# Hybrid decoder trunk on Trainium2: the gated output of tiles 5 to 15 turned by DMA, the norm weight folded into the output weights, and the gated output computed ahead of the state update

### Which function is being tuned?

```python
def gla_mixer(h, s0, w_in, w_a_up, b_a_up, g_onorm, w_out):
    q, k, v, gate, a_low = split(h @ w_in)
    ...
    o, s_new = gla_chunked(q, k, v, log_a, s0, chunk)      # state carried from chunk to chunk
    o = rmsnorm(o, g_onorm)                                # over the 256 values of each head
    o = o.reshape(bsz, t, GLA_VW) * jax.nn.silu(gate)
    return o @ w_out, s_new

def trunk(x, ...):          # layer 0: gla_mixer, layer 1: a chunked gated MLP, then a final rmsnorm
    x = x + gla_mixer(rmsnorm(x, g0), ...)
    x = x + cmlp_mixer(rmsnorm(x, g1), ...)
    return rmsnorm(x, norm_final), ...
```

### What was edited?

For tiles 5 to 15 the eight PE transposes and the DVE copy out of PSUM are replaced by one DMA with transpose, issued by SyncE (SP) once `og` is complete; the `out` products of these tiles wait for it. The norm weight is multiplied into the output weights in SBUF once, by 16 DVE instructions in the start-up (`scale_out`), so the remaining copies out of PSUM are plain ones. In stages 5 to 16 DVE computes `og` ahead of the state update `gla_P`.

```diff
--- before.py
+++ after.py
@@ -19,6 +19,7 @@
 TOTAL = 207360
 NPRO = 4
 NFU = 5
+TD0, TD1 = 5, 16
 NDIR = 4
 NX = 5
 NSA = 7
@@ -276,6 +277,10 @@
     def ogT(t):
         return ogT_more[t - 2] if t in (2, 3) else ogT_main
 
+    def ogT_turns(t):
+
+        return t if t < TD0 else t - (TD1 - TD0)
+
     def one_tenant(t):
 
         return 1 if t == 4 else t - 1
@@ -289,7 +294,7 @@
     def sm(c, n=1):
         return smalls[:, c:c + n]
 
-    GON8, DUMMY, ONE_AP, EPS_AP = sm(80, 8), sm(92), sm(93), sm(94)
+    DUMMY, ONE_AP, EPS_AP = sm(92), sm(93), sm(94)
     SSQ4, LNV4, RS4 = [sm(8, 4), sm(12, 4)], [sm(16, 4), sm(20, 4)], [sm(24, 4), sm(28, 4)]
     SSQ4S, LNV4S, RS4S = sm(32, 4), sm(36, 4), sm(40, 4)
     MV, VLN, VRS = [sm(50, 2), sm(52, 2)], [sm(54), sm(55)], [sm(56), sm(57)]
@@ -328,6 +333,7 @@
     dummy_act = sem("dummy_act")
     o_pe, S_pe, P_dve, Sbf_dve, Sbf_pro = [sem(n) for n in ("o_pe", "S_pe", "P_dve", "Sbf_dve", "Sbf_pro")]
     rs4_act, og_dve, ogT_pe, ogT_dve = sem("rs4_act"), sem("og_dve"), sem("ogT_pe"), sem("ogT_dve")
+    ogT_dma, wO_dve = sem("ogT_dma"), [sem("wO0_dve"), sem("wO1_dve")]
     out_pe, x1_dve = [sem("out0_pe"), sem("out1_pe")], [sem("x10_dve"), sem("x11_dve")]
     elast_dve, kdT_dve, Sbf_act, Ss_pe, Ss_dve, oS_pe, oTs_act = [sem(n) for n in (
         "elast_dve", "kdT_dve", "Sbf_act", "Ss_pe", "Ss_dve", "oS_pe", "oTs_act")]
@@ -376,7 +382,7 @@
             "sc": lambda: (sc_dve, turn(t)),
             "o": lambda: (og_dve, 4 * c + 2 * j + 2),
             "S": lambda: (P_dve, 4 * c + 2 * j + 2),
-            "ogT": lambda: (ogT_dve, t),
+            "ogT": lambda: (ogT_dve, ogT_turns(t)),
             "out": lambda: (x1_dve[j], t),
             "Ss": lambda: (Ss_dve, 4 * t + 2 * j + 2),
             "oTs": lambda: (oTs_act, t + 1),
@@ -641,8 +647,11 @@
         def gla_out(t, j):
             ps = fresh(pe, "out", (t, j))
             if t == 1:
-                pe.wait_ge(wO_in[j], 64)
-            pe.wait_ge(ogT_dve, t)
+                pe.wait_ge(wO_dve[j], 1)
+            if TD0 <= t < TD1:
+                pe.wait_ge(ogT_dma, 16 * (t - TD0 + 1))
+            else:
+                pe.wait_ge(ogT_dve, ogT_turns(t))
             project_T(ps, ogT(t), w_out_A, j * 512).then_inc(out_pe[j], 1)
 
         def sample_state(bq):
@@ -835,7 +844,8 @@
             if s == S1:
                 sample_o()
             gla_g(s, 0)
-            gla_ogT(s - 1)
+            if s - 1 < TD0:
+                gla_ogT(s - 1)
             gla_g(s, 1)
             if S0 <= s < S1:
                 sample_state(2 * (s - S0))
@@ -935,6 +945,12 @@
                 sp.wait_ge(Sb_out[bq % NSB], 16 * (bq // NSB))
             sp.dma_start(out=st_slots[bq % NSB], in_=st_d[bq]).then_inc(Sb_in[bq % NSB], 16)
 
+        def turn_og(t):
+            sp.wait_ge(og_dve, 4 * t)
+            sp.wait_ge(out_pe[0], t - 1)
+            sp.wait_ge(out_pe[1], t - 1)
+            sp.dma_start(out=ogT(t), in_=og[:, :], transpose=True).then_inc(ogT_dma, 16)
+
         def store_S(bq):
             sp.wait_ge(Ss_dve, 4 * bq + 4)
             sp.dma_start(out=sts_d[bq], in_=st_slots[bq % NSB]).then_inc(Sb_out[bq % NSB], 16)
@@ -970,6 +986,8 @@
         load_S(3)
         for s in range(5, NT):
             keep_x1(s - 2)
+            if TD0 <= s - 1 < TD1:
+                turn_og(s - 1)
             u = 2 * (s - S0)
             if S0 < s < S1 and u - 1 + NSB < 16:
                 load_S(u - 1 + NSB)
@@ -1344,8 +1362,6 @@
             dve.wait_ge(vec_in, 16)
             dve.tensor_scalar(out=ngq[:, 0:8], in0=vecT[:, 0:8], scalar1=float(DK ** -0.5), scalar2=None,
                               op0=ALU.mult).then_inc(init_dve, 1)
-            dve.tensor_copy(out=GON8.rearrange("p (a b) -> p a b", b=2),
-                            in_=vecT[:, 16:18].unsqueeze(1).to_broadcast([128, 4, 2])).then_inc(init_dve, 1)
             dve.tensor_scalar(out=lnbK[:, 0:8], in0=vecT[:, 18:26], scalar1=float(D), scalar2=None,
                               op0=ALU.mult).then_inc(init_dve, 1)
 
@@ -1369,7 +1385,7 @@
 
         def setup_C(i):
             dve.wait_ge(wsum_pe, i + 1)
-            dve.wait_ge(init_dve, 3)
+            dve.wait_ge(init_dve, 2)
             if i == 0:
                 dve.wait_ge(bs_in, 16)
             for k in range(8):
@@ -1510,7 +1526,9 @@
         def gla_og(t):
             c = t - 1
             dve.wait_ge(rs4_act, 3 * c + 3)
-            if c > 0:
+            if TD0 <= c < TD1:
+                dve.wait_ge(ogT_dma, 16 * (c - TD0 + 1))
+            elif c > 0:
                 dve.wait_ge(ogT_pe, c)
             dve.wait_ge(g_act[0], t + 1)
             dve.wait_ge(g_act[1], t + 1)
@@ -1519,17 +1537,21 @@
                                          scalar=RS4[t % 2][:, h:h + 1], in1=sg_buf(t)[:, hsl(h)], op0=ALU.mult,
                                          op1=ALU.mult).then_inc(og_dve, 1)
 
+        def scale_out(j):
+            dve.wait_ge(wO_in[j], 64)
+            for k in range(8):
+                done = dve.tensor_scalar(out=w_out_A[:, k, half(j)], in0=w_out_A[:, k, half(j)],
+                                         scalar1=vecT[:, 16 + k % 2:17 + k % 2], scalar2=None, op0=ALU.mult)
+            done.then_inc(wO_dve[j], 1)
+
         def gla_ogT(t):
-            dve.wait_ge(ogT_pe, t)
+            dve.wait_ge(ogT_pe, ogT_turns(t))
             if t in (2, 3):
                 dve.wait_ge(enc_act, nth_k(t - 2) + 1)
             if t >= 4:
                 dve.wait_ge(out_pe[0], one_tenant(t))
                 dve.wait_ge(out_pe[1], one_tenant(t))
-            if t == 1:
-                dve.wait_ge(init_dve, 3)
-            dve.tensor_tensor(out=ogT(t), in0=chunks(banks_bf[bk("ogT", t)][:, 0:1024]),
-                              in1=GON8.unsqueeze(2).to_broadcast([128, 8, 128]), op=ALU.mult).then_inc(ogT_dve, 1)
+            dve.tensor_copy(out=flat(ogT(t)), in_=banks_bf[bk("ogT", t)][:, 0:1024]).then_inc(ogT_dve, 1)
 
         def gla_x1(t, j):
             dve.wait_ge(out_pe[j], t)
@@ -1554,8 +1576,7 @@
 
         def sample_ogT():
             dve.wait_ge(ogTs_pe, 1)
-            dve.tensor_tensor(out=ogT_s, in0=chunks(banks_bf[bk("ogTs", 0)][:, 0:1024]),
-                              in1=GON8.unsqueeze(2).to_broadcast([128, 8, 128]), op=ALU.mult).then_inc(ogTs_dve, 1)
+            dve.tensor_copy(out=flat(ogT_s), in_=banks_bf[bk("ogTs", 0)][:, 0:1024]).then_inc(ogTs_dve, 1)
 
         def sample_x1(j):
             dve.wait_ge(outs_pe, j + 1)
@@ -1704,12 +1725,14 @@
         gla_kN(1)
         gla_scT(1)
         gla_ke(2)
+        scale_out(0)
         gla_P(1)
         gla_kN(2)
         gla_alow(4)
         gla_ke(3)
         gla_scT(2)
         gla_og(1)
+        scale_out(1)
         gla_P(2)
         gla_kN(3)
         gla_scT(3)
@@ -1735,11 +1758,12 @@
         for s in range(5, NT):
             gla_x1(3 if s == 5 else s - 2, 1)
             gla_alow_turned(s)
+            gla_og(s - 1)
             gla_P(s - 1)
-            gla_og(s - 1)
             gla_scan(s)
             gla_Sbf(s - 1)
-            gla_ogT(s - 1)
+            if s - 1 < TD0:
+                gla_ogT(s - 1)
             if S0 <= s < S1:
                 sample_state(2 * (s - S0))
             if s == S1:
```

### Where does the old version spend its time?

The page is one execution under the profiler, slowest core; times in us unless marked ns, Lnnn a source line. Parts: engine busy times, 40 slices in busy tenths (PEclk is TensorE's granted clock), DMA queues, the critical chain, the costliest instruction groups (busy, mean ns, idle before and its releaser), DMA issues.

```text
span 593.1 us, 20248 instructions; the slowest of 8 cores (591.7 to 593.2 us)
## 1 busy us (share of the span) xinstructions
PE 572.9 (97%) x7432; PEld 471.0 (79%) x7468; DVE 443.0 (75%) x983; ACT 338.6 (57%) x695; POOL 213.3 (36%) x242
## 2 busy tenths in 40 slices
PE   6899999999999999999999999999999999999995
PEld 4546887777887777887787888888888888888885
DVE  3584786888789888876668977777777777777764
ACT  3586673876667866665665245555555555555442
POOL 1002601412333213332344345444544444444332
PEclk9799999999999999999999999999999999999999
DMA  7999904666777876336657630222211112111012
GB/s 230 327 319 268 197 8 143 179 205 164 181 217 228 198 202 180 142 109 111 127 104 151 153 144 38 73 71 72 75 67 66 61 64 75 68 69 64 28 62 72
DMA packets 26433, 78.85 MB, mean 133 GB/s; under 512 B 2977, under 2 KB 5665, under 8 KB 26338
## 3 DMA queue, kind: packets, MB, share of 16 engines
q1 hardware_dynamic: 18864, 66.60, 33.3%
q0 software_dynamic: 6784, 10.49, 13.1%
q10 hardware_dynamic: 690, 0.48, 0.3%
HBM read 61.30 MB, written 26.74 MB: 148 GB/s over the span
## 4 chain that ended last, share of the span: by engine, by line
PE 92%; DMA 2%; DVE 2%; issue 1%; ACT 1%; SPq 1%; DVEq 0%; ACTq 0%
PE ps L467 50%; PE ps L460 22%; PE ps L554 7%; DMA main<-x 2%; PE ps L525 1%; PE ps L721 1%; PE ps L620 1%; PE ps L630 1%; PE ps L638 1%; PE ps L623 1%; PE ps L656 1%; PE ps L664 1%; PE ps L519 1%; PE ps L597 1%; PE ps L605 1%
## 5 line engine op out<-in xcount | busy, mean ns | idle before, releaser
L467 PE MATMUL ps<-main 128*128 128x128 bf16 x5440 | 319.4, 219 | 0.3
L467 PEld LDWEIGHTS ps<-main 128*128 128x128 bf16 x5440 | 309.5, 98 | 5.7 <-issue 1.0
L460 PE MATMUL ps<-main 128*128 128x512 bf16 x600 | 139.9, 381 | 4.9 <-DVE main L1332 1.8
L460 PEld LDWEIGHTS ps<-main 128*128 128x128 bf16 x624 | 59.2, 98 | 66.6 <-issue 5.9
L1176 ACT ACT_TABLE_LOAD x16 | 20.5, 1283 | 118.7 <-DVE main L1571 118.7
L1838 POOL TENSOR_TENSOR main<-main 128x1024 bf16<-128x1024 f32 x13 | 30.6, 2356 | 149.2 <-ACT main L1059 149.2
L1865 POOL TENSOR_TENSOR main<-main 128x512 f32<-128x512 f32 x15 | 19.1, 1272 | 104.9 <-ACT main L1192 104.9
L1127 ACT ACTIVATE main<-ps 128x256 bf16<-128x256 f32 x64 | 23.6, 384 | 54.0 <-PE ps L623 54.0
L554 PE MATMUL ps<-main 128*128 128x272 bf16 (+2 forms) x276 | 45.6, 307 | 0.6
L1828 POOL TENSOR_TENSOR main<-main 128x512 f32<-128x512 f32 x30 | 38.1, 1269 | 22.0 <-ACT main L1049 22.0
L1567 DVE BATCH_NORM_STATS2 main<-ps 128x6 f32<-128x512 f32 x34 | 23.6, 698 | 29.8 <-PE ps L460 29.8
(11 more groups left out here) (155 smaller groups left out, 823.9 us busy)
## 6 DMA issues: line engine op xcount, KB each, us to landing
main<-w_gla SPq DMA_DIRECT2D x24, 512.0 KB, 11.6
main<-x SPq DMA_DIRECT2D x17, 512.0 KB, 4.8
main<-st SPq DMA_DIRECT2D x16, 512.0 KB, 9.7
x_kept<-main SPq DMA_DIRECT2D x16, 512.0 KB, 8.9
sts<-main SPq DMA_DIRECT2D x16, 512.0 KB, 3.7
main<-w_cmlp POOLq DMA_DIRECT2D x32, 256.0 KB, 9.0
main<-x_kept SPq DMA_DIRECT2D x16, 512.0 KB, 4.1
y<-main SPq DMA_DIRECT2D x15, 512.0 KB, 3.0
```

The costliest lines, as they stand in the source:

```text
L460: done = pe.matmul(ps[:, 0:512], lhsT=hT[:, kt, :], rhs=w3[:, kt, c0:c0 + 512], start=(kt == 0), stop=(kt == 7))
L467: done = pe.matmul(ps[:, col(r)], lhsT=w3[:, kt, c0 + r * 128:c0 + r * 128 + 128], rhs=hT[:, kt, :], start=(kt == 0), stop=(kt == 7))
```

### How long did it take before?

| | |
|---|---|
| time, median of 3 runs | 595.35 us (595.25 to 595.65) |
| the profiled execution's own time | 594.91 us |
| its span on the slowest core (core 5) | 593.2 us |
| spans of the eight cores | 591.7 to 593.2 us |
| PE busy | 572.9 us, 97% |
| DVE busy | 443.0 us, 75% |
| ACT busy | 338.6 us, 57% |
| POOL busy | 213.3 us, 36% |
| chain that ended last | PE 92%, DMA 2%, DVE 2%, issue 1%, ACT 1% |

### What was expected?

The prediction took PE, busy without a gap in stages 5 to 16, as the chain. Its terms, -4.8 + 10.8 + 2.5 + 0.5 = +9.0 us, gave 604.3 us, range 597 to 615.

### Faster or slower?

Run time went up by 3.1%.

The changed kernel takes 614.08 us (median of 4 runs, 613.46 to 614.58) against 595.3 us of the kernel before: ratio 1.031, 95% interval 1.0297 to 1.0323, 18.8 us slower. The forecast was 604.3 us with 597 to 615 us as its range: the direction and the mechanism held, the size was half. Some executions of these kernels, the one before among them, took 7 to 16% longer at a lower granted clock on one half of the chip; all times here are medians without them.

What follows compares the result with a forecast made beforehand.

Steps and rivals of the forecast that it cites:

- transposes off PE, waits for the turned tile included: Tiles 5 to 15: transposes leaving PE's chain give back 4.8 us; a tail of late stages adds 0.5 us.
- gated output ahead of the state update: Stages 5 to 16: the 1.65 us gated output delays the state update, so PE waits for a PSUM bank, +10.8 us.
- scalings in the start-up: Start-up: eight scalings of 128x512 stand ahead of the first state copy, on the chain; +2.5 us, more if weights land late.
- 0.44 us of transposes per stage comes back on PE: Between the first two gate products in the chain lie 0.44 us; 11 stages give back 4.8 us.
- the first gate product takes the first S bank: After eight products from o to the last v piece take all eight banks, the first gate product gets the first S bank.
- this wait is 0.9 us in each of 12 stages: PE's wait for half the state update, ending near 198.5, is about 0.85 us, with the restart 0.9; 10.8 us in all.
- the turned tile lands just in time: Transposing DMA, queued behind the kept tile issued at 193.6, lands near 204 to 206; output product starts about 206.7; 0.5 us added.

### Why the direction was right and the size was half

The main cause of the 18.8 us is the order on VectorE, which now computes the gated output ahead of the state update. Swapping the two in the kernel before, and nothing else, costs 17.6 us (613.10 against 595.47). It acts through PSUM banks: TensorE's first gate product is given the bank that the state update has yet to empty. With the changed order kept, but the S banks (those that hold the state increment) listed as kept for 5,400 instead of 3,500 ns, the gate products take other banks, and the kernel takes 595.83 instead of 614.08 us.

| part | forecast | measured by a run |
|---|---|---|
| transposes off PE, waits for the turned tile included | -4.8 + 0.5 | -4.2 (the transposing DMAs without the new order and the scalings, 591.25 against 595.43 us) |
| gated output ahead of the state update | +10.8 | +17.6 (the two lines swapped in the kernel before) |
| scalings in the start-up | +2.5 | +5.2 (changed kernel without them, 608.92 us) |
| sum | +9.0 | +18.6, and +18.8 for the whole change |

The measured parts depend on each other: with the old order the scalings cost 2.3 us (593.53 against 591.25) and not 5.2, and putting the old order back into the changed kernel takes off 20.6 us (614.08 to 593.53).

- *That 0.44 us of transposes per stage comes back on PE, 4.8 us in all:* right. The DMAs alone made the kernel 4.2 us faster; a sample stage went from 18.12 to 17.67 us.
- *That the first gate product takes the first S bank, and so waits for the state update:* right in eleven of the twelve stages, and read from the kernel's list of banks before any trace showed a wait there. In stage 13 the list gives that bank to a product of the samples, which waited in its place.
- *That this wait is 0.9 us in each of 12 stages, 10.8 us:* the step that failed; the term was too small. It was 1.33 us in each of ten stages (19.45 against 18.12 us in the kernel with the two lines swapped). The forecast's own figures, a half update that ends at 198.5 and a product due at 197.78, give 0.7 us and not the 0.85 it states. Three delays were missing or too small beside them. The state update starts 1.96 us later than before and not 1.73, above all because the gated output needs ScalarE's norm factors and VectorE idled 0.34 us for them, where the state update had gone straight ahead. PE restarts 0.18 us behind the end of the half update, for which 0.05 was allowed. And 197.78 is the chain's entry for the gate product, while the timeline has the engine begin it at 197.61. Two stages are not like the others either: with the two lines swapped, stage 5, where ScalarE comes late, had a wait of 2.3 us, and stage 13 grew by 1.9 us. Ten times 1.33, 2.3 and 1.9 make 17.5 of the 17.6 us.

How stage 5 of the changed kernel ran, in the chain of core 2 (start us, us, what):

```profile
107.89 1.28 ACT L1136
...
109.39 1.47 ACT main L1145 x8
...
110.94 0.31 ACT main L1149
...
112.24 1.26 DVE main L1536 x3
113.50 0.79 DVE main L1513 x2
114.29 0.14 issue
114.43 2.42 PE ps L466 x8
```

  A function table load, then the squares and the norm factor on ScalarE, then the gated output and half the state update stand in a row ahead of PE. The gate product behind them took 2.42 us instead of 1.73, with the granted clock at a mean of 0.83 from 110 to 120 us. All eight cores waited 2.3 to 2.4 us here. On cores 1, 5 and 6 the clock stayed at 1.00 behind the wait and the stage lasted 20.6 to 20.7 us; on the other five it fell and the stage lasted 22.3 us. So the wait cost up to 1.6 us more than itself.
- *That the scalings cost 2.5 us, more if the weights land late:* the second term too small, though it named its reason; no row stood behind the 2.5. Where the weights had landed, the eight scalings took 2.18 us on VectorE, and the six cores with landed weights took no longer than cores do without the scalings (603.4 to 607.0 against 603.5 to 607.1 us). On the two slowest cores VectorE waited 1.8 and 2.3 us for the weights and then took 3.95 and 3.41 us, PE idled 5.1 and 4.7 us, and its clock fell. The slowest core sets the time, so the late case was the one to price.
- *That the turned tile lands just in time, at 204 to 206 in its stage, behind the kept tile:* too late for the changed kernel, and harmless. In one sample stage of core 2 the kept tile, issued at 187.19, landed 8.2 us later, at 195.4, and the turned tile 1 us behind it, at 196.4 (4.6 us after its issue; 3.2 to 5.5 in the eleven stages), 4.7 us before its product at 201.14. In the changed kernel PE never waited for one on its slowest core. With the order put back it was nearly as forecast: in one stage the tile landed at 207.2 us for a product at 208.25. In the three faster kernels with these DMAs PE on the slowest core waited one to three times, for 1.3 to 2.3 us in all.

### What carries over to other kernels?

When one engine's work is reordered, price it by what its old position released: here the work that was moved back, not the work that was moved ahead, held the bank that TensorE needed next. A list that hands out banks by estimated durations must be changed together with the order (one number was worth 18 us). Add to the delay the inputs that the work now in front waits for. Work put into a start-up before a value on the chain should wait for nothing that lands late on some core, for the slowest core and the clock behind its wait set the time.

### What did the runs show of the hardware?

A DMA with transpose of 128x1024 bf16 within SBUF took 1.24 us of SyncE's queue and landed 4.6 us after issue, beside stores and loads (DMA share 0.73 from 125 to 270 us); in the kernel whose list keeps the S banks for 5,400 ns one of the eleven took 8.9 us. It moves in small pieces: packets under 512 bytes rose from 2,977 to 14,593, which is 1,056 for each of the eleven.

```profile
L952 SPq DMA_TRANSPOSE main<-main x11: 1238/1240/1355, 134.8 to 327.2; - x11
...
DMA to landing us min/median/max: 3.2/4.6/5.5
```

One scaling of 128x512 bf16 took 0.34 us as a rule and up to 1.45 us on core 2 (the line's durations there, ns min/median/max):

```profile
L1543 DVE TENSOR_SCALAR main<-main x16: 334/340/1447, 71.1 to 81.5; 128x512 bf16<-128x512 bf16 x16
```

The long one began at 71.14 beside an addition on POOL (GpSimd) that ran from 71.18 to 72.44 us, and another took 0.81 us beside POOL's next addition, from 72.58 to 73.42 us. Core 7 has the same pair, with 0.91 and 0.81 us. On core 5, where POOL was idle from 67.6 to 69.6 us, all eight ran at the usual pace. The Trainium skill, page "SBUF — State Buffer", section "Who interferes with whom", says that VectorE in a two-port mode and GpSimd exclude each other for whole instructions. The trace agrees in that each long scaling ended 0.15 to 0.16 us behind POOL's addition, though it has the first one start 0.04 us ahead of POOL, and no run here took POOL's work away to prove it.

After PE's idle 5.08 us in the start-up and 2.3 us in stage 5 the granted clock of core 2 fell from 1.00 to means of 0.80 and 0.83, and rose again while PE worked on. The same 2.3 us left cores 1, 5 and 6 at 1.00, and so did the waits of 1.2 us in the later stages on core 2 (1.00 from 125 to 270 us). The Trainium skill, page "TensorE: Matmul & The Clock Gate", section "What's actually happening", says that the throttled clock is the default and that activity releases it; the trace agrees in that the clock of core 2, at 0.50 when PE set to work again at 76 us, was back at 1.00 from 82 us, with PE at work all the time.
